# Carrying one copy of a block inverse through its levels, and two bank pairs for its last products

## What was changed

Only `gy` is updated by a product in each level. For all levels but the last, `gx` is made anew from `gy` by four TensorE transposes (into the banks that held the product for `gx`), two steps behind, and ScalarE copies it out, in place of a product on TensorE and a subtraction on VectorE. The products with values and keys use banks 6 and 7 for even chunks and 2 and 3 for odd ones, and wait for the copies of two chunks before.

```diff
+        BANK_UW = ((6, 7), (2, 3))
...
 def level_first(g):
                     c = g % TT
                     pe.wait_ge(lv_done, g + 1)
-                    if g < TT:
-                        pe.wait_ge(x0_done, c + 1)
-                    else:
-                        pe.wait_ge(xy_done, updated(g - TT + 1))
+                    pe.wait_ge(x0_done, g + 1)
...
 def level_second(g):
                     if g >= 2:
-                        pe.wait_ge(xy_done, updated(g - 1))
+                        pe.wait_ge(xy_done, g - 1)
                     for h in range(GH):
-                        if g < N_LEVEL - TT:
-                            pe.matmul(PS[:, 2 + g % 2, hs(h)], gy[:, c, hs(h)], gp[:, c, hs(h)], start=True, stop=True)
                         mm = pe.matmul(PS[:, 4 + g % 2, hs(h)], gp[:, c, hs(h)], gy[:, c, hs(h)], start=True, stop=True)
                     mm.then_inc(xx_ready, 1)
+
+                def turned_back(g):
+
+                    c = g % TT
+                    pe.wait_ge(xy_done, g + 1)
+                    if g >= 2:
+                        pe.wait_ge(x0_done, TT + g - 1)
+                    for h in range(GH):
+                        mm = pe.transpose(PS[:, 2 + g % 2, hs(h)], gy[:, c, hs(h)], cc("ident"))
+                    mm.then_inc(x0_ready, 1)
...
                     if g:
                         level_second(g - 1)
+                    if 2 <= g < G - TT + 2:
+                        turned_back(g - 2)
 
                 for c in range(TT):
-                    pe.wait_ge(xy_done, updated(G - TT + c + 1))
+                    pe.wait_ge(xy_done, G - TT + c + 1)
                     if c == 0:
-                        pe.wait_ge(x0_done, TT)
+                        pe.wait_ge(x0_done, G)
                         pe.wait_ge(std_ready, nth("pre2") + 1)
-                    else:
-                        pe.wait_ge(u_done, c)
-                        pe.wait_ge(wt_done, c)
+                    elif c >= 2:
+                        pe.wait_ge(u_done, c - 1)
+                        pe.wait_ge(wt_done, c - 1)
+                    u, w = BANK_UW[c % 2]
                     for h in range(GH):
-                        pe.matmul(PS[:, 6, hs(h)], gy[:, c, hs(h)], v_at(h, c), start=True, stop=True)
-                        mm = pe.matmul(PS[:, 7, hs(h)], kbg[:, c, hs(h)], gy[:, c, hs(h)], start=True, stop=True)
+                        pe.matmul(PS[:, u, hs(h)], gy[:, c, hs(h)], v_at(h, c), start=True, stop=True)
+                        mm = pe.matmul(PS[:, w, hs(h)], kbg[:, c, hs(h)], gy[:, c, hs(h)], start=True, stop=True)
...
 ScalarE, step g
                     act.activation(gp[:, g % TT, :], bank(g % 2), ACT.Copy).then_inc(lp_done, 1)
+                    if 2 <= g < N_LEVEL - TT + 2:
+                        act.wait_ge(x0_ready, TT + g - 1)
+                        act.activation(gx[:, (g - 2) % TT, :], bank(2 + g % 2), ACT.Copy).then_inc(x0_done, 1)
...
                     act.wait_ge(uw_ready, c + 1)
-                    act.activation(gx[:, c, :], bank(6), ACT.Copy).then_inc(u_done, 1)
+                    act.activation(gx[:, c, :], bank(BANK_UW[c % 2][0]), ACT.Copy).then_inc(u_done, 1)
...
 VectorE, step g
                     if g >= TT:
-                        dve.wait_ge(xy_done, updated(g - TT + 1))
-                    if g < N_LEVEL - TT:
-                        dve.tensor_tensor(gx[:, c, :], gx[:, c, :], bank(2 + g % 2), ALU.subtract).then_inc(xy_done, 1)
+                        dve.wait_ge(xy_done, g - TT + 1)
                     dve.tensor_tensor(gy[:, c, :], gy[:, c, :], bank(4 + g % 2), ALU.subtract).then_inc(xy_done, 1)
...
                     dve.wait_ge(uw_ready, c + 1)
-                    dve.tensor_copy(gp[:, c, :], bank(7)).then_inc(wt_done, 1)
+                    dve.tensor_copy(gp[:, c, :], bank(BANK_UW[c % 2][1])).then_inc(wt_done, 1)
```

More of the change, by code:

```diff
@@ L412, in build @@
         N_LEVEL = (LEVELS - 1) * TT
-        updated = lambda g: 2 * g if g <= N_LEVEL - TT else N_LEVEL - TT + g
         gstd = kbg
@@ L981, in _ @@
                 pe.wait_ge(w_lo_done, n + 14)
-                pe.wait_ge(xy_done, updated(G))
+                pe.wait_ge(xy_done, G)
                 pe.wait_ge(u_done, TT)
```

## The computation

```python
a_mat = jnp.einsum("bhnid,bhnjd->bhnij", k_beta, k) * decay_strict
eye = jnp.eye(CHUNK, dtype=jnp.float32)
t_inv = lax.linalg.triangular_solve(eye + a_mat, jnp.broadcast_to(eye, a_mat.shape),
                                    left_side=True, lower=True)
u = t_inv @ (v * beta[..., None])
w = t_inv @ (k_beta * jnp.exp(g)[..., None])
...
def step(state, xs):
    v_new = u_c - jnp.einsum("bhcd,bhde->bhce", w_c, state)
    o = q_dec @ state + p_c @ v_new
    state = state * jnp.exp(gl)[..., None, None] + jnp.einsum("bhcd,bhce->bhde", k_c, v_new)
```

## Baseline

| | |
|---|---|
| median of three runs | 2368.89 us (2367.11 to 2370.29) |
| profiled execution | 2365.26 us, span 2363.6 us |
| PE busy | 2255.7 us (95%) |
| DVE busy | 1154.1 us (49%) |
| ACT busy | 720.2 us (30%) |
| chain that ended last | PE 90%, DVE 7%, ACT 2% |
| first and last start of L935 | 1808.4 us, 1875.5 us |

### One profiled run, no edit

One profiled execution on the slowest core, in us unless ns is written; L12 is line 12 of the kernel. 1 busy time (PEld: TensorE's weight loads), 2 busy tenths in 40 slices (PEclk: granted clock), 3 DMA queues, 4 the chain that ended last, 5 costly groups with the idle time before them and its releaser, 6 DMA issues.

```text
span 2363.6 us, 25478 instructions
## 1 busy us (share of the span) xinstructions
PE 2255.7 (95%) x9824; PEld 1757.7 (74%) x9824; DVE 1154.1 (49%) x1440; ACT 720.2 (30%) x907; POOL 29.4 (1%) x60
## 2 busy tenths in 40 slices
PE   6999999999899999989989999999999988999996
PEld 4868677786588888768868888877658866878875
DVE  7645353434677232343553323357777666422424
ACT  3221121212434122232234312234654324323311
POOL 0000000000000000000000000000000000000000
PEclk7999999999999999999999999999899999999998
DMA  7232322323277222222322222232101011222221
GB/s 310 72 120 89 120 83 77 120 71 120 89 284 266 89 100 96 89 71 89 107 71 89 95 101 89 89 105 89 54 19 37 19 36 54 95 101 89 89 100 43
DMA packets 32748, 231.88 MB, mean 98 GB/s; under 512 B 3760, under 2 KB 4016, under 8 KB 5552
## 3 DMA queue, kind: packets, MB, share of 16 engines
q1 hardware_dynamic: 23904, 171.98, 20.7%
q0 software_dynamic: 6912, 50.33, 5.6%
q10 hardware_dynamic: 1872, 8.73, 1.0%
HBM read 228.93 MB, written 2.10 MB: 98 GB/s over the span
## 4 chain that ended last, share of the span: by engine, by line
PE 90%; DVE 7%; ACT 2%; issue 1%; DMA 1%; DVEq 0%; POOL 0%; ACTq 0%; POOLq 0%
PE PS L470 26%; PE PS L472 25%; PE PS L471 25%; PE PS L593 3%; PE PS L584 2%; DVE rv L1597 1%; PE PS L935 1%; PE PS L947 1%; PE PS L848 1%; PE PS L813 1%; PE PS L946 1%; DVE cv L1950 1%; DMA ada_raw<-ada 1%; DVE w_lo L1494 1%; DVE kbg L2106 1%
## 5 line engine op out<-in xcount | busy, mean ns | idle before, releaser
L1494 DVE TENSOR_TENSOR w_lo<-raw,w_hi 128x2048 fp32r<-128x2048 f32 x162 | 371.1, 2291 | 672.8 <-ACT w_hi L1059 672.8
L470 PE MATMUL PS<-act_hi,w_hi 128*128 128x512 f32 x1632 | 655.7, 402 | 40.0 <-DVE act_lo L1507 23.4
L471 PE MATMUL PS<-act_lo,w_hi 128*128 128x512 f32 x1632 | 648.9, 398 | 0.0
L472 PE MATMUL PS<-act_hi,w_lo 128*128 128x512 f32 x1632 | 648.5, 397 | 0.0
L1059 ACT ACTIVATE w_hi<-raw 128x2048 fp32r<-128x2048 f32 x162 | 310.2, 1915 | 1107.9 <-PE PS L472 1097.9
L470 PEld LDWEIGHTS PS<-act_hi,w_hi 128*128 128x128 f32 x1632 | 309.0, 189 | 122.2 <-issue 36.1
L471 PEld LDWEIGHTS PS<-act_lo,w_hi 128*128 128x128 f32 x1632 | 309.2, 189 | 76.4 <-issue 2.2
L472 PEld LDWEIGHTS PS<-act_hi,w_lo 128*128 128x128 f32 x1632 | 308.6, 189 | 75.9
L470 PE MATMUL PS<-hid_hi,w_hi 128*128 128x512 f32 (+1 forms) x672 | 266.1, 396 | 0.9 <-ACT sg L1455 0.9
L471 PE MATMUL PS<-hid_lo,w_hi 128*128 128x512 f32 (+1 forms) x672 | 265.4, 395 | 0.0
L472 PE MATMUL PS<-hid_hi,w_lo 128*128 128x512 f32 (+1 forms) x672 | 265.4, 395 | 0.0
(11 more groups left out here) (358 smaller groups left out, 2262.0 us busy)
## 6 DMA issues: line engine op xcount, KB each, us to landing
raw<-slabs SPq DMA_DIRECT2D x162, 1024.0 KB, 4.7
ada_raw<-ada POOLq DMA_DIRECT2D x44, 1024.0 KB, 5.0
early_raw<-ada POOLq DMA_DIRECT2D x4, 1024.0 KB, 21.0
toep<-decay ACTq DMA_DIRECT2D x5, 768.0 KB, 4.2
x<-x_t ACTq DMA_DIRECT2D x1, 2048.0 KB, 9.5
out_t<-x SPq DMA_DIRECT2D x4, 512.0 KB, 2.6
rs<-ctx_t ACTq DMA_DIRECT2D x1, 1024.0 KB, 14.0
con<-consts ACTq DMA_DIRECT2D x1, 642.0 KB, 4.0
```

The source lines that it names most:

```text
L470: pe.matmul(o, w[0], a[0], start=first, stop=False)
L471: pe.matmul(o, w[0], a[1], start=False, stop=False)
L472: return pe.matmul(o, w[1], a[0], start=False, stop=last)
L1494: dve.tensor_tensor(w_lo[:, k % 2, :], raw[:, k % 2, :], w_hi[:, k % 2, :].bitcast(F32), ALU.subtract).then_inc(w_lo_done, 1)
```

## Forecast, written ahead of the run

TensorE was taken to set the pace in the level stage. 6.7 us there and 3.3 us from the banks made 10 us; the forecast was 2359.5 us, range 2355 to 2364.

## Timing with the edit

The kernel now needs 0.57% less time.

The changed kernel took 2355.81 us (median of five runs, 2351.48 to 2356.58) against 2367.12 us for the kernel before in the same comparison. The ratio over all these runs is 0.9943, with a 95% interval of 0.9929 to 0.9958: about 0.57% faster, some 13.5 us. The two medians lie only 11.3 us apart, because the changed kernel's runs fall into two groups, three at 2355.8 to 2356.6 us and two at 2351.5 to 2352.2 us, and the median is one of the upper group. The profiled execution took 2355.81 us, with a span of 2354.1 us, 9.5 us under the span before.

A forecast was written before the change was run, and what follows sets the result against it.

The forecast's parts named there:

- TensorE's saving: Level stage: four transposes replace the `gx` product in 20 steps, 0.33 us less each, 6.7 us in all.
- the rate of the transposes: Level stage: eight transposes took 1.12 us in the chain, so four were put at 0.56 us a step.
- new waits: Level stage, where VectorE splits a slab or ScalarE loads a table: 1 us of added waiting expected.
- What comes back through VectorE: Level stage: VectorE loses 13.7 us of `gx` subtractions; its lighter load gives back about 1 us.
- The longer way round through ScalarE: Level stage: 20 ScalarE copies of 0.59 us, about 1.8 us of work under a 2.35 us step, hidden in most steps.
- The strongest way to slower: Level stage: ScalarE's in-order copies stretch steps by 0.7 us, 14 us over 20, to 2373 us; chance of slower 0.04.
- The second pair of banks: Products with values and keys: all copies but the last run under the products, 3.3 us less.

The follow-up runs named there:

- a second comparison: The changed kernel itself timed once more, unaltered, against the kernel before: 2352.36 us, ratio 0.9940 (0.9927 to 0.9952).

## Afterwards

### Why the prediction was right in direction and too small

**The main cause** of the faster kernel is the time that TensorE spends on a level step. Before, a step was twelve float32 products of 0.22 us, 2.68 us; after, eight products and four transposes of 0.11 us, 2.23 us. With the transposes replaced by products with the identity, and nothing else changed, the level stage took 65.4 us; with the transposes 58.9 us: 6.5 us. Both traces have one stretch of half clock in the stage, as has the kernel before with its 69.3 us, and its records take 1.5 to 1.6 us longer for it in each of the three. In the first of two traces of the changed kernel, with 57.4 us, the granted clock was 1.00 from 1810 to 1867 us, with 80 transposes among the products. The Trainium skill ("TensorE: Matmul & The Clock Gate", Part 4: PE-mode transpose) says that a transpose does not count as busy for the clock in the way a product does; this trace shows no cost from that.

**TensorE's saving: the rate of the transposes was mis-sized.** The forecast took 0.56 us for four transposes, from eight that took 1.12 us, and so 6.7 us over 20 steps. They took 0.44 us. The eight were a group behind a wait, and such a group carries a start-up: eight records of the first product took 1.16 us behind a wait and 0.89 us in a row. What TensorE saves is 20 x 0.45 = 8.9 us. Of these 6.5 us showed in the stage, because a faster TensorE waits more for VectorE's mask (1.2 us with products with the identity, 3.1 us with transposes), 0.4 us for ScalarE, and has one more start-up of 0.27 us behind a wait. The forecast's 6.7 us lies near these 6.5 us by luck: two errors, a saving put too low and 2.4 us of new waits of which it counted 1, offset each other.

**What comes back through VectorE: the step that failed.** The forecast set what VectorE's lighter load gives back equal to 1 us of new waits, so nothing net. With products with the identity in place of the transposes, TensorE had as much to do as before and VectorE 20 subtractions fewer: the stage fell from 69.3 to 65.4 us, 3.9 us, well over the 2.4 us of new waits. The other way round, with the transposes kept and 20 subtractions put back on VectorE, it rose from 58.9 to 62.0 us, 3.1 us. Where VectorE splits a weight slab (2.3 us), the mask for TensorE's next step stands behind the split, and a subtraction ahead of it delays the mask. TensorE's wait for it was 4.1 us before, 1.2 us with the subtractions gone and TensorE's work unchanged, and 4.6 us with the transposes and the subtractions back.

The 3.9 us are not the subtractions alone. Before, the products for `gx` alternated with those for `gy`; what turns `gx` now stands behind them, and VectorE has its operand 0.89 us earlier in TensorE's step. At the first slab split TensorE's wait fell from 1.93 to 0.61 us, and one subtraction accounts for 0.6 of these 1.3 us; that the rest is the order of the products is read from the chain, and no run parts the two. The 3.1 us in turn were measured at TensorE's shorter step, which leaves VectorE less room than it had before. In the forecast's terms the levels gained, at like clock (69.3 to 58.9), 8.9 + 3.9 - 2.4 = 10.4 us, where it had 6.7 + 1 - 1 = 6.7.

**The longer way round through ScalarE stayed hidden, as forecast.** The strongest way to slower that the forecast named, ScalarE's copies behind the transposes stretching each step by 0.7 us, did not come: TensorE waited 0.4 us for ScalarE in the whole stage.

**The second pair of banks gave the 3.3 us forecast.** The products with values and keys took 11.4 us before and 8.1 after; with only this part of the change in the kernel, also 8.1. The kernel with that part alone was 0.12% faster than the kernel before (0.02 to 0.21%), about 2.8 us.

**Not foreseen: the clock.** In the profiled execution the levels had no half clock, a further 1.5 us less (58.9 against 57.4 us in two executions of the same kernel), while the scan over the chunks behind them took 42.1 instead of 37.9 us with two of its steps at half clock. That kept the profiled gain at 9.5 us where the levels and the products with values and keys won 15.2. The Trainium skill ("TensorE: Matmul & The Clock Gate", Terms) puts the penalty at the throttled time times one minus the clock ratio. By that, two windows of 3.0 and 5.5 us inside the half-clock stretches of the scan would cost 4.3 us as an estimate, and the trace's 4.2 us is near it.

Over all runs the change is worth 0.57% and, in a second comparison, 0.60%, 13.5 and 14.2 us of 2367; the 10.4 us of the levels at like clock and the 3.3 us of the banks come to 13.7. The forecast was 9.4 us. Its terms add up to 10 us, which is 2358.9 us, and the 2359.5 us that it gave stand 0.6 us above that without a reason. The levels gave 3.7 us more than it had: 2.2 us are the rate of the transposes, and 1.5 us what came back through VectorE beyond the new waits.

### What to carry to other kernels

Read the rate of an operation from a group in the middle of a row of work, not from one that starts behind a wait: the start-up was a fifth of the 1.12 us of the eight transposes here. When work leaves an engine that is not the bottleneck, look at what that engine does ahead of the operand the bottleneck waits for; at each slab split here a subtraction stood in front of the mask. To separate two engines' shares, put the same number of the dearer operation back on one engine at a time, and see that the order of the work stays the same; here it did not, and one share stayed open.

### What the runs showed of the hardware

A float32 transpose of 128x128 on TensorE shows as one record and takes 0.11 us in a row, a float32 product of that size two records and 0.22 us: half, with the clock at 1.00 for both.

The granted clock fell to 0.50 at different places in different executions of the same kernel: in one inside the scan, in another at the start of the levels. After the same idle waits of 2.24 and 2.85 us it fell in the first trace of the changed kernel and stayed at 1.00 in its second trace and in that of the kernel before. With the waits filled by eight products it stayed at 1.00 in the one trace taken, which does not show that the filling did it.
